# Seven token-norm factors as a power -0.5 on GpSimd, in place of a root on ScalarE and a reciprocal on VectorE

**Trace summary.** One profiled execution on the slowest core, in us unless ns is written; L12 is line 12 of the kernel. 1 busy time (PEld: TensorE's weight loads), 2 busy tenths in 40 slices (PEclk: granted clock), 3 DMA queues, 4 the chain that ended last, 5 costly groups with the idle time before them and its releaser, 6 DMA issues.

```text
span 1528.0 us, 26868 instructions
## 1 busy us (share of the span) xinstructions
PE 1406.2 (92%) x10540; PEld 1321.6 (86%) x10540; DVE 1044.0 (68%) x1998; ACT 830.1 (54%) x1825; POOL 237.9 (16%) x210
## 2 busy tenths in 40 slices
PE   5969976789999887799998999999999999999997
PEld 5944543689999886799998899999999999999997
DVE  6844665568878456646999777888875566556555
ACT  4641312567644155445444788888875554455453
POOL 1000000310000100105997322222210000000000
PEclk9987977889999699899999999999999999999999
DMA  7520000289899153355565344454455555656663
GB/s 261 182 82 1 28 14 14 70 276 322 295 316 320 56 194 90 111 161 150 176 180 166 113 151 144 147 151 142 151 152 179 180 183 186 185 180 183 187 183 111
DMA packets 68170, 243.37 MB, mean 159 GB/s; under 512 B 7658, under 2 KB 7978, under 8 KB 67596
## 3 DMA queue, kind: packets, MB, share of 16 engines
q1 hardware_dynamic: 66960, 234.91, 49.2%
q10 hardware_dynamic: 780, 4.25, 0.8%
q0 software_dynamic: 304, 2.49, 0.4%
HBM read 240.57 MB, written 1.05 MB: 158 GB/s over the span
## 4 chain that ended last, share of the span: by engine, by line
PE 76%; DVE 17%; ACT 3%; DMA 1%; issue 1%; POOL 1%; ACTq 0%; DVEq 0%
PE bank L368 21%; PE bank L369 21%; PE bank L370 21%; PE bank L733 4%; DVE bank L1492 2%; DVE w_lo L1088 2%; PE bank L612 1%; PE bank L488 1%; DVE acts L1440 1%; PE bank L460 1%; DMA ring<-in_tiles 1%; DVE acts L1470 1%; DVE rstd L1093 1%; DVE parts L1230 1%; DVE bank L1496 1%
## 5 line engine op out<-in xcount | busy, mean ns | idle before, releaser
L1088 DVE TENSOR_TENSOR w_lo<-ring,w_hi 128x512 fp32r<-128x512 f32 x702 | 488.7, 736 | 176.2 <-ACT w_hi L788 163.2
L368 PE MATMUL bank<-h_hi,w_hi 128*128 128x256 f32 x1824 | 533.4, 292 | 36.2 <-DVE h_lo L1343 12.9
L369 PE MATMUL bank<-h_lo,w_hi 128*128 128x256 f32 x1824 | 523.7, 287 | 0.0
L370 PE MATMUL bank<-h_hi,w_lo 128*128 128x256 f32 x1824 | 523.1, 287 | 0.0
L788 ACT CAST w_hi<-ring 128x512 fp32r<-128x512 f32 x792 | 452.5, 617 | 69.8 <-PE bank L370 40.9
L368 PEld LDWEIGHTS bank<-h_hi,w_hi 128*128 128x128 f32 x1824 | 357.4, 196 | 46.9 <-issue 23.0
L369 PEld LDWEIGHTS bank<-h_lo,w_hi 128*128 128x128 f32 x1824 | 358.1, 196 | 0.1
L370 PEld LDWEIGHTS bank<-h_hi,w_lo 128*128 128x128 f32 x1824 | 357.6, 196 | 0.0
L368 PE MATMUL bank<-g_hi,w_hi 128*128 128x256 f32 x1024 | 289.9, 283 | 0.5 <-DVE w_lo L1088 0.4
L369 PE MATMUL bank<-g_lo,w_hi 128*128 128x256 f32 x1024 | 289.8, 283 | 0.0
L370 PE MATMUL bank<-g_hi,w_lo 128*128 128x256 f32 x1024 | 289.8, 283 | 0.0
(11 more groups left out here) (268 smaller groups left out, 1607.4 us busy)
## 6 DMA issues: line engine op xcount, KB each, us to landing
ring<-in_tiles SPq DMA_DIRECT2D x140, 512.0 KB, 4.2
ring<-in_experts_u SPq DMA_DIRECT2D x128, 512.0 KB, 3.6
ring<-in_experts_v SPq DMA_DIRECT2D x128, 512.0 KB, 4.2
ada_w<-in_w_ada SPq DMA_DIRECT2D x64, 384.0 KB, 4.6
const<-in_const ACTq DMA_DIRECT2D x1, 2976.0 KB
att<-in_att POOLq DMA_DIRECT2D x1, 2048.0 KB, 8.5
xT<-in_x SPq DMA_DIRECT2D x1, 1024.0 KB, 6.0
out<-acts SPq DMA_DIRECT2D x4, 256.0 KB, 2.2
```

Source lines behind the costliest of these rows:

```text
L368: mm(out, weight[0], moving[0], start=start, stop=False, skip_group_check=skip)
L369: mm(out, weight[0], moving[1], start=False, stop=False, skip_group_check=skip)
L370: return mm(out, weight[1], moving[0], start=False, stop=stop, skip_group_check=skip)
L1088: tt(w_lo[:, j % 2, half(n)], ring[:, j % RING, half(n)], w_hi[:, j % 2, half(n)], ALU.subtract).then_inc(rest_by_vector, 1)
```

**Starting point.**

- median of 3 runs: 1529.61 us (1525.64 to 1531.46)
- the profiled execution's own time, its span: 1529.28 us, 1528.0 us
- TensorE matmul busy (PE): 1406.2 us, 92%
- VectorE busy (DVE): 1044.0 us, 68%
- ScalarE busy (ACT): 830.1 us, 54%
- GpSimd busy (POOL): 237.9 us, 16%

**Computes.**

```python
def rmsnorm(x, g):
    xf = x.astype(jnp.float32)
    y = xf * lax.rsqrt(jnp.mean(xf * xf, axis=-1, keepdims=True) + EPS)
    return (y * g.astype(jnp.float32)).astype(x.dtype)

def second_block(...):
    mod = jnp.einsum('bd,de->be', jax.nn.silu(c), w_ada[l]) + b_ada[l]
    sh1, sc1, g1, sh2, sc2, g2 = jnp.split(mod[:, None, :], N_MOD, axis=-1)
    h = rmsnorm(x, norm1_g[l]) * (1.0 + sc1) + sh1
    ...
    x = x + g1 * mixed
    h2 = rmsnorm(x, norm2_g[l]) * (1.0 + sc2) + sh2
    x = x + g2 * peer_ffn(h2, peer_wq[l], peer_subkeys[l], peer_u[l], peer_v[l])
    return rmsnorm(x, final_g)
```

**Change tried.** ScalarE's instruction now only scales the sum by 1/1024 and adds epsilon. GpSimd raises the result to the power -0.5 in place, with the exponent from a new constant column, and signals `rstd_ready`. VectorE waits for that signal where it had computed the reciprocal. GpSimd's seven calls stand at fixed places of its program: the first ahead of its 128x2048 sum of `h_hi` and `h_lo`, the third ahead of the clearing of `acc`, the last at its end. The two roots of the group norms are left as they were.

```diff
-for _name, _n in (("ident", P), ("ones", P), ("iota", P), ("eps", 1), ("zeros", HALF)):
+for _name, _n in (("ident", P), ("ones", P), ("iota", P), ("eps", 1), ("power", 1), ("zeros", HALF)):
...
         def root(bank):
-            act(rstd[:, :], banks[bank][:, 0:T], ACT.Sqrt, bias=eps_col, scale=1.0 / D).then_inc(norm_root, 1)
+            act(rstd[:, :], banks[bank][:, 0:T], ACT.Identity, bias=eps_col, scale=1.0 / D).then_inc(norm_root, 1)
...
         def reciprocal_root(n):
-            nc.vector.wait_ge(norm_root, n)
-            nc.vector.reciprocal(rstd[:, :], rstd[:, :]).then_inc(rstd_ready, 1)
+            nc.vector.wait_ge(rstd_ready, n)
...
+        def inverse_root(n):
+            nc.gpsimd.wait_ge(norm_root, n)
+            nc.gpsimd.tensor_tensor(rstd[:, :], rstd[:, :], cst("power", 1).to_broadcast([P, T]), ALU.pow).then_inc(rstd_ready, 1)
+
...
+        inverse_root(1)
         nc.gpsimd.wait_ge(mix_h_rest, DC)
         tt(scratch[:, :, :], h_hi[:, :, :], h_lo[:, :, :], ALU.add).then_inc(whole_ready, 1)
...
+        inverse_root(2)
 
         for c in range(DC):
             add_residual(yT, c)
-        nc.gpsimd.wait_ge(rstd_ready, 3)
+        inverse_root(3)
         nc.gpsimd.memset(acc[:, :], 0.0).then_inc(acc_cleared, 1)
...
+        inverse_root(4)
         for c in range(DC):
             add_residual(yT2, DC + c)
+        inverse_root(5)
...
+        inverse_root(6)
...
         for g in range(N_GROUPS):
             hot_difference(g)
+        inverse_root(7)
```

More of the change, by code:

```diff
@@ L1674, in constants @@
         "ident": np.eye(P), "ones": np.ones((P, P)),
-        "iota": np.tile(lanes, (P, 1)), "eps": np.full((P, 1), EPS),
+        "iota": np.tile(lanes, (P, 1)), "eps": np.full((P, 1), EPS), "power": np.full((P, 1), -0.5),
         "zeros": np.zeros((P, HALF)),
```

**Outcome.**

| | before | after |
|---|---|---|
| median | 1530.44 us | 1795.38 us |
| lowest to highest | 1525.64 to 1531.46 | 1789.09 to 1795.87 |
| the profiled execution's own time, its span | 1529.28 us, 1528.0 us | 1795.61 us, 1794.3 us |
| GpSimd busy | 237.9 us | 525.1 us |

What follows compares the result with a forecast made beforehand. TensorE is busiest, but around each token norm it waits for a serial chain ending in the factors. Six norms times (9 - 1.75), 43 us, plus 4 us gave 1577 us, range 1541 to 1670.

Steps and rivals of the forecast that it cites:

- the direction: For the whole kernel, slower by over 0.5%, given a chance of 0.85.
- the price of the power: At each norm, GpSimd's 128x256 power was estimated at 9 us, 4 to 25 possible, replacing VectorE's 1.75 us reciprocal.
- the same sum: Over the kernel, six norms on the path times (9 - 1.75), 43 us, plus 4 us, giving 1577 us.
- The path: Around token norms TensorE stands still for a serial chain where the factors end last; six norms count, norm 4 doesn't.
- Norm 4 was to hide its share: Behind norm 4, TensorE sums modulation for 20.27 us; some 10 us are free, so its power adds nothing.
- The 4 us for the sum of h at norm 1 and a colder TensorE: GpSimd's 5.56 us sum pushed into VectorE's first tiles at norm 1, and colder TensorE after longer idling: 4 us added.
- The way to the other side: At six norms, a one-pass power of 0.74 us saves about 1 us each: 1523.5 us; called unlikely, faster given 0.05.

**Why the direction was right and the size wrong.**

**The main cause.** One power of 128x256 elements on GpSimd takes 41.14 us where the reciprocal on VectorE took 1.75, and everything behind a norm waits for it at six of the seven norms: 6 x 39.4 = 236 us. In the 41 us of such a power TensorE is busy for at most 5.1 us (norm 1) and VectorE and ScalarE for at most 2.4 us each. At the norm beside the 96 modulation products, norm 4, 25 of the 39.4 us come through, and 5 us come from the stages around. That is 266 us, the difference of the spans (1794.3 and 1528.0). With the power on half of the tokens in every norm the time fell from 1795.38 to 1651.47 us, by 143.9 us for 141.0 us less of power: no other cause is left that is more than a few us.

**The step that failed: the price of the power.** The prediction had no row of a power and took it as about a dozen passes at the 0.74 us of GpSimd's add: 9 us, at most 25. It took 41.14 us, as long as 55.6 such adds. With that in place of 9 the same sum, six norms and 4 us of rest, gives 1530 + 236 + 4 = 1770 us, and norm 4's 25 us make it 1795, the measured time. A count of passes has no footing: nothing in the rows of before bounded the number of steps in a power from above, so the range should have reached far higher.

**The path was right.** Factors are waited for by everything behind a norm, and norms 2, 3, 5, 6 and 7 each cost 39.3 to 39.5 us by the starts in the two chains, which is the power less the reciprocal.

**Norm 4 was to hide its share.** The prediction let the modulation products hide norm 4's power whole. With 10 us free that could hold for 9 us of power, not for 41. About 10 us of slack were read from GpSimd's end against TensorE's, and they are there, but a longer delay also draws in the 5.08 us of sums for norm 5, behind the modulation, which then overlap with the residual adds and squares but for 1.39 us. With the power at norm 4 alone the time rose by 23.6 us (19 to 29), and norm 5's factors began 25.0 us later: 14.4 us are hidden.

**The 4 us for the sum of h at norm 1 and a colder TensorE came out about right in size, in part by luck.** 5.0 us arose in the stages around the norms. The sum does push back VectorE's first piece behind norm 1, by 1.6 us, but GpSimd also begins that norm's power 1.9 us sooner than VectorE had begun its reciprocal, which the prediction did not have, and the two cancel. With the power at norm 1 alone the kernel took 42.6 us longer (35 to 47). In the changed kernel the second tile's products begin 39.2 us later, and then lose some 2 us: behind the pause they advance at 0.21 us each and not 0.12, with a granted clock of 0.51 in the 4.7 us from 63.0, near its lower level (1.2 GHz), and of 1.00, its higher level (2.4 GHz), in the 12.3 us behind. Another 1.2 us are lost later in that stage, with a granted clock of 0.52 in the six us from 122, against 0.72 in the six us from 81 of the kernel before. That these are the power's is not shown: with neither power nor reciprocal, the factor being one ScalarE instruction, the granted clock at that place was as low, 0.50 in the four us from 82.

**The way to the other side** would have needed a power in one pass of 0.74 us. GpSimd's product in the very same form took 0.61 us, so the price is the operation's own and not that of its form, its exponent, its values or its partitions: powers with a base or an exponent of 1, with a full exponent tile and on a single partition all took 161 to 164 ns per column, as the seven did (161).

**Where there was something to gain.** The factors were on the path, so a shorter way to them pays. With the reciprocal dropped and ScalarE giving the inverse root in one instruction of 0.47 us, with its table loaded ahead, the kernel took 1520.23 us against 1530.41, ratio 0.9935 (0.9922 to 0.9948). At norm 1 nothing came: the second tile's first product began at 23.93 us, against 23.82, since the tile's load and GpSimd's sum of h ended last there. Norm 4's factors were hidden by the modulation products already. The 1.78 us from the root to the end of the reciprocal at the other five norms are 8.9 us, inside the 8 to 12 us of the interval. What the remaining 1.3 us are is open; in the profiled execution 1.8 us came in the stage behind norm 1, at a granted clock of 1.00 against 0.58 in the four us from 82. That clock varies without an edit: a kernel that differs from this one only behind that stage, with the group norms' factors by ScalarE too, showed 0.50 there.

**What to carry to other kernels.**

An operation that no row of the trace has is not priced by counting imagined passes of a plain one; put one into the idle time of its engine, in two shapes, and read its cost per column before it goes onto a path that everybody waits for. On GpSimd a float power costs per column, whether one partition or all 128 hold data, so factors that stand in 128 equal rows are the worst layout for it: 256 factors spread over the partitions would be two columns, and two columns took 0.70 us where 256 took 41.1. What spreading them and bringing them back would cost, no run shows. For a serial step between two stages count what ends it: here the shortest chain was one instruction on the engine that was there already.

**What the runs showed of the hardware.**

GpSimd's power takes 41138 ns / 256 = 161 ns per column, on one partition as on 128, its add of 256 columns 738 ns / 256 = 2.9 ns. Among the seven powers no first call is dearer (41127 to 41157 ns).

Beside GpSimd's adds of 128x2048, put where nobody waits for them, VectorE's w_lo pieces (the 128x512 rests of the rounded weights, made from two tensors in SBUF) took 3929 ns on average, about the 3.83 us of an add; beside the powers, which also read two tensors, they took 696 ns in the same stretch. The same wait shows at norm 1: the w_lo piece that runs beside GpSimd's 128x2048 sum ends 0.56 us behind the sum's end, in the kernel before (23.22 and 23.78 us) as in the changed one (62.44 and 63.00 us). The Trainium skill, SBUF — State Buffer, section "Who interferes with whom", says that a VectorE instruction with two SBUF inputs contends with a GpSimd instruction that reads SBUF, and that the port pair which they share is an exclusive lock. The adds agree with this (76.6 us of adds cost 57.7 us of time); the powers don't: 254 us of them cost nothing (ratio 1.0006, 0.9991 to 1.0021). What in the power leaves the way free, no run shows.
